# First FFN of a two-layer decoder trunk: the norm's root moved from the pair sums into h for pairs 9 to 22, and a later load of the bias table

### What does this kernel compute?

```python
D_MODEL, SEQ, DEPTH, D_FF = 1024, 512, 2, 2816

def rms_norm(x, gain):
    y = x * lax.rsqrt(jnp.mean(x * x, axis=-1, keepdims=True) + EPS)
    return y * gain

def conv_glu_ffn(h, w_up, conv_w, conv_b, w_down):
    a = h @ w_up                                   # (SEQ, 2 * D_FF)
    c = depthwise_causal_conv(a, conv_w) + conv_b  # width 3
    g, val = jnp.split(c, 2, axis=-1)
    return (jax.nn.silu(g) * val) @ w_down

def reference(x, ...):
    h = x
    h = h + sgu_mixer(rms_norm(h, mix_norm[0]), ...)
    h = h + conv_glu_ffn(rms_norm(h, ffn_norm[0]), ffn_w_up[0], ...)   # the first FFN
    h = h + swa_mixer(rms_norm(h, mix_norm[1]), ..., rel_bias)         # scores = q k + bias[head, q, k]
    h = h + conv_glu_ffn(rms_norm(h, ffn_norm[1]), ffn_w_up[1], ...)
    return h
```

### What was edited?

For pairs 0 to 7 nothing changes in the sums. For pairs 8 to 21 the moving operand is a new tile `rooted`, h times gain times root, split in high and low like the old one; the multiplication of the pair's sums by `r_row` is left out there. `rooted` is made in pairs 1 to 5: eight VectorE operations (two each in pairs 1 to 4), four ScalarE roundings and four VectorE subtractions (one each in pairs 2 to 5). `rooted` lies in the memory of the bias table, and `h_rooted`, its unsplit form, in that of `pt` of the attention. The DMA of the bias table (69 partitions x 16 heads x 196 floats, from a table in HBM) is issued by ScalarE's queue after the loop over the pairs and not before it. Two semaphores per part of the mixer's tables become one.

```diff
@@ -78,6 +78,7 @@
 WS_0, WS_1 = 0, P
 WS_COLS = WS_1 + WIN - LEAD
 WS_PARTS = ((0, 0, P, WS_0), (1, LEAD, WIN, WS_1))
+ROOTED = 8
 LATE = {GROUPS: 6, PAIRS: 4}
 MIX_AFTER = (8, 11, 14, 17)
 U_RING = 7
@@ -224,9 +225,13 @@
         fq_p = sb("fq_p", [P, 2, 2, NO])
         h1 = sb("h1", [P, D_MODEL])
         h1_t = sb("h1_t", [P, KT, NQ])
+        norm_mem = ExitStack()
+        rooted = sb("rooted", [P, KT, 2, WIN], F32R, norm_mem)
+        norm_mem.close()
         bias = sb("bias", [P, HEADS, WIN])
         pt = sb("pt", [P, 2, 2, 2, 4 * NQ])
         q_sq = sb("q_sq", [P, D_MODEL])
+        h_rooted = pt[:].rearrange("p c t x n -> p (c t x n)")[:, 0:KT * WIN].rearrange("p (k n) -> p k n", k=KT)
 
         h1_junk = q_sq[:, 0:512]
         o_h = sb("o_h", [P, KT // 2, NQ], F32R)
...
@@ -507,7 +514,7 @@
                 pool.wait_ge(tail_joined, TAIL - 1)
                 for i in range(len(MIX_AFTER)):
                     four = slice(4 * i, 4 * i + 4)
-                    pool.wait_ge(b_landed[i], 16)
+                    pool.wait_ge(mix_landed[i], 32)
                     pool.tensor_tensor(mix_b[:, four, WIN - TAIL:], mix_b[:, four, WIN - TAIL:], tail_t[:, 0, four, :],
                                       ALU.add).then_inc(tail_placed, 1)
 
...
@@ -743,10 +750,6 @@
 
             act.wait_ge(lines_stored, 16)
             act.wait_ge(gated_lo, GROUPS)
-            act.dma_start(bias[0:NQ, :, :],
-                          bass.AP(lines.tensor, NQ - 1, [[LINE - 1, NQ], [NQ * LINE, HEADS], [1, WIN]]))\
-                .then_inc(bias_landed, 16)
-
             def silu(pp):
                 act.wait_ge(conv_2, 2 * pp + 1)
                 act.activation(ff_c[:, pp % 4, 0, :], ff_c[:, pp % 4, 0, :], ACT.Silu).then_inc(silu_done, 1)
@@ -755,8 +758,16 @@
                 act.wait_ge(prod, pp + 1)
                 act.activation(act_h[:, pp, :], ff_p[:, pp % 2, :], ACT.Copy).then_inc(prod_hi, 1)
 
+            def spread_rooted(i):
+                two = slice(2 * i, 2 * i + 2)
+                act.wait_ge(root_made, 2 * i + 2)
+                act.activation(rooted[:, two, 0, :], h_rooted[:, two, :], ACT.Copy).then_inc(rooted_hi, 1)
+
             def conv_bias(pp):
-                act.wait_ge(ff_scaled, pp + 1)
+                if pp < ROOTED:
+                    act.wait_ge(ff_scaled, pp + 1)
+                else:
+                    act.wait_ge(main_free, G_UP0 + pp + 1)
                 if pp >= 4:
 
                     act.wait_ge(prod, pp - 3)
@@ -777,12 +788,18 @@
                     act.activation(ff_t[:, pp % 2], ps[:, bank:bank + 2, WIN:2 * WIN], ACT.Copy).then_inc(up_copied, 1)
                 else:
                     advance(C_DN0 + pp - PAIRS + 1)
+                if 2 <= pp <= 5:
+                    spread_rooted(pp - 2)
                 if 1 <= pp <= PAIRS:
                     conv_bias(pp - 1)
                 if 2 <= pp <= PAIRS + 1:
                     silu(pp - 2)
                 if pp >= 3:
                     product_hi(pp - 3)
+            act.wait_ge(chunk_used, C_DN0)
+            act.dma_start(bias[0:NQ, :, :],
+                          bass.AP(lines.tensor, NQ - 1, [[LINE - 1, NQ], [NQ * LINE, HEADS], [1, WIN]]))\
+                .then_inc(bias_landed, 16)
 
             for m in range(KT):
                 advance(ahead_of(C_DN0, PAIRS, m))
@@ -1121,6 +1138,17 @@
                     dve.scalar_tensor_tensor(out=c_, in0=ff_a[:, pp % 2, z, 0:WIN], scalar=gain(pc), in1=c_,
                                              op0=ALU.mult, op1=ALU.add).then_inc(conv_2, 1)
 
+            def root_tile(d):
+                dve.scalar_tensor_tensor(out=h_rooted[:, d, :], in0=h[:, d, win], scalar=gain(PC_FFN + d),
+                                         in1=r_row[:, 0:WIN], op0=ALU.mult, op1=ALU.mult).then_inc(root_made, 1)
+
+            def rooted_low(i):
+                two = slice(2 * i, 2 * i + 2)
+                dve.wait_ge(rooted_hi, i + 1)
+                dve.wait_ge(root_made, 2 * i + 2)
+                dve.tensor_tensor(rooted[:, two, 1, :], h_rooted[:, two, :], rooted[:, two, 0, :].bitcast(F32),
+                                  ALU.subtract).then_inc(rooted_lo, 1)
+
             for pp in range(PAIRS):
                 advance(C_UP0 + 2 * pp + 2)
                 dve.wait_ge(up_copied, pp + 1)
@@ -1130,11 +1158,17 @@
                 dve.tensor_tensor(a, ps[:, bank:bank + 2, 0:WIN], ff_t[:, pp % 2], ALU.add).then_inc(main_free, 1)
                 if pp >= 1:
                     tap_1(pp - 1)
-                dve.wait_ge(main_free, G_UP0 + pp + 1)
-                dve.tensor_tensor(a, a, r_row[:, 0:WIN].unsqueeze(1).broadcast_to([P, 2, WIN]), ALU.mult)\
-                    .then_inc(ff_scaled, 1)
+                if pp < ROOTED:
+                    dve.wait_ge(main_free, G_UP0 + pp + 1)
+                    dve.tensor_tensor(a, a, r_row[:, 0:WIN].unsqueeze(1).broadcast_to([P, 2, WIN]), ALU.mult)\
+                        .then_inc(ff_scaled, 1)
                 if pp >= 1:
                     tap_0(pp - 1)
+                if 2 <= pp <= 5:
+                    rooted_low(pp - 2)
+                if 1 <= pp <= 4:
+                    root_tile(2 * pp - 2)
+                    root_tile(2 * pp - 1)
             advance(C_DN0 + 1)
             tap_1(PAIRS - 1)
             tap_0(PAIRS - 1)
@@ -1382,14 +1416,14 @@
                                   start=True, stop=True)
                 m.then_inc(row_spread, 1)
 
-            def split_tile(c, n, first, dst, ks=range(KT)):
+            def split_tile(c, n, first, dst, ks=range(KT), both=hn_s[:, :, :, win], high=hn_h[:, :, win]):
 
                 pe.wait_ge(lo_split, c + 1)
                 for k in ks:
                     if first:
                         pe.wait_ge(hn_lo, KT * n + k + 1)
-                    m = mm2(dst, w_h[:, c % RING, blk(k)], w_l[:, c % RING, blk(k)], hn_s[:, k, :, win],
-                            hn_h[:, k, win], k == 0, k == KT - 1)
+                    m = mm2(dst, w_h[:, c % RING, blk(k)], w_l[:, c % RING, blk(k)], both[:, k], high[:, k],
+                            k == 0, k == KT - 1)
                 if ks.stop == KT:
                     m.then_inc(chunk_used, 1)
 
@@ -1557,8 +1591,12 @@
                 else:
                     pe.wait_ge(main_free, G_UP0 + pp - 2)
                 for z in range(2):
-                    split_tile(C_UP0 + 2 * pp + z, 1, pp == 0 and z == 0,
-                               ps[:, PAIR_BANKS[pp % 3] + z, 0:2 * WIN])
+                    dst = ps[:, PAIR_BANKS[pp % 3] + z, 0:2 * WIN]
+                    if pp < ROOTED:
+                        split_tile(C_UP0 + 2 * pp + z, 1, pp == 0 and z == 0, dst)
+                    else:
+                        pe.wait_ge(rooted_lo, KT // 2)
+                        split_tile(C_UP0 + 2 * pp + z, 1, False, dst, range(KT), rooted[:], rooted[:, :, 0, :])
                     if pp == 0 and z == 0:
                         sums(1)
                     if pp == 1 and z == 0:
```

More of the change, by code:

```diff
@@ L271, in build @@
         raw_landed = [sem(f"raw_landed{i}") for i in range(RAW_A + RAW_B)]
-        ws_landed = [sem(f"ws_landed{i}") for i in range(len(MIX_AFTER))]
-        b_landed = [sem(f"b_landed{i}") for i in range(len(MIX_AFTER))]
+        mix_landed = [sem(f"mix_landed{i}") for i in range(len(MIX_AFTER))]
         lines_stored = sem("lines_stored")
@@ L336, in build @@
         silu_done = sem("silu_done")
+        root_made = sem("root_made")
+        rooted_hi = sem("rooted_hi")
+        rooted_lo = sem("rooted_lo")
         prod = sem("prod")
@@ L442, in _ @@
                         sp.wait_ge(mean_ready, 1)
-                    sp.dma_start(mix_w[:, four, 0:WS_COLS], ws_t[i]).then_inc(ws_landed[i], 16)
-                    sp.dma_start(mix_b[:, four, :], b_s[i]).then_inc(b_landed[i], 16)
+                    sp.dma_start(mix_w[:, four, 0:WS_COLS], ws_t[i]).then_inc(mix_landed[i], 16)
+                    sp.dma_start(mix_b[:, four, :], b_s[i]).then_inc(mix_landed[i], 16)
             for j in range(2):
@@ L532, in _ @@
             for g in range(GROUPS):
-                pool.wait_ge(ws_landed[g // 4], 16)
+                pool.wait_ge(mix_landed[g // 4], 32)
                 w = mix_w[:, g, 0:WS_COLS]
```

### What did one profiled run look like?

One profiled execution on the slowest core, in us unless ns is written; L12 is line 12 of the kernel. 1 busy time (PEld: TensorE's weight loads), 2 busy tenths in 40 slices (PEclk: granted clock), 3 DMA queues, 4 the chain that ended last, 5 costly groups with the idle time before them and its releaser, 6 DMA issues.

```text
span 453.3 us, 7920 instructions; the slowest of 8 cores (451.7 to 453.3 us)
## 1 busy us (share of the span) xinstructions
PE 444.7 (98%) x2828; PEld 379.5 (84%) x2828; DVE 383.7 (85%) x643; ACT 307.3 (68%) x536; POOL 198.7 (44%) x219
## 2 busy tenths in 40 slices
PE   8899999999999999999999999999999999999996
PEld 8799999999999999999999999996655455555663
DVE  3778888898477899999999997787887788889995
ACT  6576578765544787877877674555772987887772
POOL 2304915676142213565555543226320176676720
PEclk9999999999999999999999999999999999999999
DMA  7999998752699887876667677774647999999992
GB/s 215 304 320 330 327 290 244 215 155 80 186 325 324 252 277 244 236 220 214 216 206 234 210 213 255 224 240 145 201 167 228 324 298 318 345 330 320 319 349 68
DMA packets 33534, 112.98 MB, mean 249 GB/s; under 512 B 3597, under 2 KB 6205, under 8 KB 33495
## 3 DMA queue, kind: packets, MB, share of 16 engines
q1 hardware_dynamic: 31120, 110.38, 76.6%
q10 hardware_dynamic: 2247, 2.05, 1.5%
q0 software_dynamic: 128, 0.05, 0.1%
HBM read 111.02 MB, written 1.45 MB: 248 GB/s over the span
## 4 chain that ended last, share of the span: by engine, by line
PE 78%; DVE 6%; DMA 6%; ACT 5%; issue 2%; POOL 1%; SPq 1%; ACTq 0%; DVEq 0%; POOLq 0%
PE ps L1363 30%; PE ps L1364 14%; PE ps L1441 6%; PE ps L1443 6%; PE ps L1442 6%; PE ps L1436 5%; DMA raw_a<-stream 5%; DVE w_l L933 3%; ACT w_h L641 3%; PE ps L1460 2%; PE ps L1462 2%; PE ps L1461 2%; PE ps L1518 2%; DMA raw_b<-stream 1%; POOL q_stat L590 1%
## 5 line engine op out<-in xcount | busy, mean ns | idle before, releaser
L933 DVE TENSOR_TENSOR w_l<-raw_a,w_h 128x1024 fp32r<-128x1024 f32 x125 | 155.8, 1265 | 24.3 <-ACT w_h L641 23.7
L1363 PE MATMUL ps<-hn_s,w_h 128*128 128x392 f32 x480 | 142.0, 366 | 0.1
L641 ACT ACTIVATE w_h<-raw_a 128x1024 fp32r<-128x1024 f32 x125 | 128.6, 1050 | 18.0 <-DMA raw_a<-stream 16.4
L1364 PE MATMUL ps<-hn_s,w_l 128*128 128x196 f32 x480 | 121.1, 252 | 0.0
L1364 PEld LDWEIGHTS ps<-hn_s,w_l 128*128 128x128 f32 x480 | 91.9, 191 | 0.0
L1363 PEld LDWEIGHTS ps<-hn_s,w_h 128*128 128x128 f32 x480 | 90.2, 188 | 0.3 <-DVE hn_s L954 0.3
L1363 PE MATMUL ps<-act_s,w_h 128*128 128x392 f32 x304 | 88.7, 364 | 0.0
L1364 PE MATMUL ps<-act_s,w_l 128*128 128x196 f32 x304 | 76.8, 252 | 0.0
L933 DVE TENSOR_TENSOR w_l<-raw_b,w_h 128x1024 fp32r<-128x1024 f32 x54 | 66.2, 1255 | 9.2 <-ACT w_h L641 9.2
L573 POOL TENSOR_TENSOR ff_p<-ff_c 128x196 f32<-128x196 f32 x22 | 35.3, 1605 | 57.7 <-ACT ff_c L752 57.7
L641 ACT ACTIVATE w_h<-raw_b 128x1024 fp32r<-128x1024 f32 x54 | 54.8, 1048 | 6.2 <-DMA raw_b<-stream 6.2
(11 more groups left out here) (192 smaller groups left out, 772.0 us busy)
## 6 DMA issues: line engine op xcount, KB each, us to landing
raw_a<-stream SPq DMA_DIRECT2D x134, 512.0 KB, 6.8
raw_b<-stream SPq DMA_DIRECT2D x64, 512.0 KB, 7.5
mix_w<-ws_t SPq DMA_DIRECT2D x4, 520.0 KB, 12.4
mix_b<-b_s SPq DMA_DIRECT2D x4, 392.0 KB, 13.1
rel_lines<-line_sb ACTq DMA_DIRECT2D x1, 1138.5 KB, 20.4
raw_a<-stream SPq DMA_DIRECT2D x4, 256.0 KB, 7.2
bias<-rel_lines ACTq DMA_DIRECT2D x1, 845.2 KB
first<-x_first SPq DMA_DIRECT2D x1, 544.0 KB, 4.9
```

The source lines that it names most:

```text
L641: act.activation(halves(c)[0], raw(c), ACT.Copy).then_inc(hi_split, 1)
L933: dve.tensor_tensor(halves(c)[1], raw(c), halves(c)[0].bitcast(F32), ALU.subtract)\
L1363: pe.matmul(both, stat_h, mov, start=start, stop=False)
L1364: return pe.matmul(both[:, 0], stat_l, mov_h, start=False, stop=stop)
```

### What were the times without the change?

| what | value |
|---|---|
| time, median of 3 | 456.87 us (456.56 to 474.57) |
| profiled execution: time / span of the slowest core | 455.21 / 453.3 us |
| spans of the eight cores | 451.7 to 453.3 us |
| TensorE / VectorE / ScalarE / GpSimd busy | 98% / 85% / 68% / 44% |
| share of the chain of waits: PE, DVE, DMA, ACT | 78%, 6%, 6%, 5% |
| granted TensorE clock, mean of the core | 1.000 |
| VectorE's root multiplication of a pair, line 1134 | 22 times, median 0.553 us |
| sum of a pair's halves, line 1130 | 22 times, median 0.552 us |
| weight split on VectorE, line 933, from raw_a | 125 times, mean 1.265 us |
| DMA, mean over the span | 249 GB/s |

### Faster or slower?

The kernel now needs 2.9% more time.

The changed kernel takes 470.39 us (median, 469.54 to 471.0), the kernel before 456.78 us beside it: ratio 1.0286, 95% interval 1.0266 to 1.0306, slower by 13.6 us.

A forecast was written before the change was run, and what follows sets the result against it. The prediction took TensorE to set the up projection's pace and the late bias table to decide the outcome: 456.9 us, less 0.4 for the earlier root, plus 10.3 of stall, gave 467 us, range 458.5 to 477.

The forecast's parts named there:

- The forecast that VectorE, blocked in its program order by the mask, would starve TensorE: First down projection: VectorE waits for the bias table at the first mask, splits no weights; TensorE stalls about 10 us.
- The forecast landing, about 291 us: Bias table's DMA, issued near 264 us: 300 packets by 278.4 us, the other 750 at 60 to 90 in a microsecond.
- The forecast that 2.3 us of the wait stay hidden in TensorE's slack, leaving 10.3 us: Down projection: TensorE needs chunk 15 only at about 285 us, hiding some 2.3 of the 12.6 us wait.
- The forecast that the root moved into h brings nothing and costs at most a microsecond: Up projection: TensorE sets the pace, so lighter VectorE work gains nothing; added work in pairs 1 to 5 costs at most 1 us.
- The forecast 0.4 us from taking the issue off ScalarE's path ahead of the root: ScalarE ahead of the splits: dropping the 0.54 us bias issue may bring root and pair 2 forward some 0.4 us.

### Why was the prediction right?

- **Main cause.** The kernel is slower because the attention's bias table, now issued at 263 us, lands at 292.9 us, while VectorE wants it at 280.0 us, in the middle of the first down projection. VectorE waits 13.0 us on the slowest core (12.1 to 13.7 over the eight), splits no weights meanwhile, and TensorE stands for 10.6 us (9.7 to 11.3). Moving only the issue of that DMA in the kernel before made it 3.5% slower (471.06 us against 455.9); moving the same bytes in two DMAs of 64 and 5 partitions took the loss away (456.74 us against 455.79).

- **The forecast that VectorE, blocked in its program order by the mask, would starve TensorE: right.** The waits of the changed kernel name exactly these two, the table's DMA ahead of VectorE's mask and VectorE's low weights ahead of TensorE. With the masks moved behind the down projection and the table as late as before, TensorE had no wait from 255 to 315 us.

- **The forecast landing, about 291 us: close.** It was 292.9 on the slowest core (289.8 to 292.9 over the eight). It rested on the table's queue, q10, getting little while weights load and 60 to 90 packets in a microsecond once the loads stop for want of free slots. The trace shows 13 in a microsecond from 272 to 278 us and 85 from 286 to 292 us, when the weight queue has no packet at all. The prediction took the rate as a fact of the queue and did not say what limits it. It is the number of engines that carry the transfer: alone, it held 20.9% of 16 engines, 3.3 of them; the same bytes as 64 and 5 partitions held 83.7%, more than two transfers of the old share would. The Trainium skill, "DMA: Bandwidth & Descriptors", section "Why a DMA increments its semaphore by 16 and not by 1", says that a DMA runs on the largest number of engines up to 16 that divides the slowest dimension of both its patterns; 69 partitions give 3 by that rule, 64 give 16, and 5 give 5. The trace is near it and not exact: 3 of 16 would be 18.8%, 4 would be 25%, and 20.9% was measured.

- **The forecast that 2.3 us of the wait stay hidden in TensorE's slack, leaving 10.3 us: the step that missed, and the main reason why 467 us was 3.4 us too low.** At the gap the slack was as computed: TensorE stood 10.6 us for a wait of 13.0. But little of it lasted. From the first mask to VectorE's last addition of the table to the scores it is 56.7 us on every core of the kernel before, and 55.9 to 57.1 us in the changed kernel, 56.4 on average. So 0.3 us of the wait stayed hidden where 2.3 were forecast, and on the slowest core none (56.9 us). The wait was also 0.4 us longer than forecast. And in the profiled execution the eight cores were on average 0.8 us later already at 108 us, ahead of the first FFN; the kernel with the table in two parts is the same up to there and was not late, so that is scatter.

- **Not forecast: the half clock, which ate about half of the slack.** On the slowest core TensorE stopped at 286.45 us, its clock fell to 0.50 after 288 us, and when it started again at 297.05 us it ran at a granted clock of 0.50 until about 302 us: 18 matmuls in 5 us where full speed gives about 35. That is nine pairs of matmuls, each 0.25 us longer, and so all of the 2.3 us on TensorE's side there. With matmuls on old data put into the gap the clock stayed at 1.00 on three cores, and the last addition to the scores came 55.4 us behind the first mask on each, against 55.9, 56.2 and 56.9 us: the half clock cost 0.5 to 1.5 us, and at full clock 1.3 us of the wait would have been hidden. The remaining 1 us of the forecast 2.3 is lost even at full clock. VectorE and ScalarE had no such slack: VectorE's first work of the attention came 24.4 us behind the first mask with the clock kept, against 24.7 us in the kernel before, so they were late by the whole wait but for 0.3 us, and TensorE needs their splits and sums. Where in the attention it meets them was not traced. The Trainium skill, "TensorE: Matmul & The Clock Gate", section "What's actually happening", holds that the low clock is the default and that activity lifts it; the trace agrees, as the clock was 0.50 in the idle stretch and rose while TensorE worked.

- **The forecast that the root moved into h brings nothing and costs at most a microsecond: right.** TensorE issues 174 matmuls from 200 to 225 us in both kernels. VectorE does fall from about 4.9 us a pair to about 4.5 behind pair 8 (two sums four pairs apart start at 211.5 and at 229.4 us), below TensorE's 4.65; but TensorE was not waiting for it. The only new gap is 0.27 us at pair 8. With the rooted h and the table issued early it is 193.3 to 193.4 us from TensorE's first matmul on `act_s`, ahead of the FFN, to the attention's first, on four cores at full clock, against 192.9 to 193.2 us in the kernel before.

- **The forecast 0.4 us from taking the issue off ScalarE's path ahead of the root: right.** From the last sum of the first layer's gating operand (line 1081 before, 1098 after) to the copy of the root's row (lines 970 and 987) it is 44.4 to 44.8 us on cores 0 to 3 before and 44.0 to 44.1 us after. The gap at pair 8 takes it back: with the table in two parts, which has both, the stretch from `act_s` to the attention is 193.0 us, as before.

### What carries over to other kernels?

A tile that takes over another one's memory moves the other one's load behind its own last use: work out when that load lands, at the rate that its queue had beside the main stream, and not at the rate of the main stream. A wait in an engine's program order costs the engine's whole queue behind it. Slack of a neighbour engine counts only as far as the waiting engine has it too and as the neighbour keeps its clock: of 2.4 us in hand at the gap 0.3 us lasted here, and 1.3 us would have with the clock kept. Where a transfer is slow, look at its queue's share when it is alone: 20.9% of 16 engines hinted that the shape of the transfer was the limit, and a cut at 64 partitions, which confirmed it, was worth 13 us here.

### What did the runs show of the hardware?

- One DMA of 69 partitions (1,104 runs of 784 bytes) held 20.9% of the 16 engines, at 67 GB/s, with nothing beside it, and 21.1% at most in the kernel before; the same bytes as 64 and 5 partitions reached 83.7% and 401 packets in 2 us.
- Beside loads of 512 KB that kept the engines over 85% busy, that DMA got 13 packets in a microsecond from 272 to 278 us; alone it got 85.
- After a stand of 10.6 us TensorE's first 5 us ran at half clock, in which one pair of matmuls (392 and 196 columns) started every 0.54 us where it is 0.29 us at full clock. Further on, where VectorE adds the table to the scores, 0.5 to 1.5 us of that was left as a cost.
